# A weight home in the value tiles, and end states moved behind the output projection, in a hybrid decoder step

## The chip, the cores and the metric

The kernel runs on the 8 cores of one Trainium2 chip. Each core computes 64 of the 512 prompt positions (and up to 2 of the 8 sample rows); there is no exchange between the cores. The metric is the device time in microseconds of the slowest core.

## The reference

One layer of a decoder. The input is normed and multiplied by a matrix of 8 blocks of 1024 columns (q, forget, value, out gate, lru input, lru gate, gate a, gate b). Two token mixers run beside each other, a linear-attention one (HGRN2, 8 heads with a 128x128 state) and a gated recurrence (RG-LRU); their outputs pass two projections, are merged by sigmoid gates, projected and normed; a SwiGLU channel mixer follows. The states at the end are outputs too.

```python
o, S_new = _hgrn2(qh, kk, vh, logf, S0, chunk)
out_a = o.reshape(B, T, HG_VW) @ w_pa
out_b = (jax.nn.gelu(ly) * h) @ w_pb
merged = sigmoid(ga) * out_a + sigmoid(gb) * out_b
x = x + _rmsnorm(merged @ w_o, n_mix_post)
gate, up = jnp.split(_rmsnorm(x, n_ffn_pre) @ w_fi, 2, axis=-1)
x = x + _rmsnorm((silu(gate) * up) @ w_fo, n_ffn_post)
```

S_new of the prompt, for the last chunk, is the decayed start state plus keys times values: these are the **end states** of the change.

## The kernel before

All weights are cut into 77 **units** of 128 x 2048 float32 (1 MB), used in a fixed order: values 0 to 3, lru input and forget 4 to 11 (U_MAIN), q 12 to 15 (U_Q), lru gate 16 to 19 (U_LY), out gate 20 to 23 (U_OG), gate a 24 to 27 (U_GA), gate b 28 to 31 (U_GB), projection b 32 to 35 (U_PB), projection a 36 to 39 (U_PA), output 40 to 43 (U_WO), channel mixer 44 to 76 (U_FFN, two "in" units a chunk of 256 hidden columns and one "out" unit some chunks later; 11 chunks).

Each unit passes four engines. SyncE loads it into a **place** (`unit`, L360). ScalarE copies it, rounded, into `wh` (`high`, L464, two pieces of 1024 columns). VectorE subtracts that from the unit into `wl` (`low`, `make_low` at L294), from unit 14 to 43 without the first 320 columns, which GpSimd does. TensorE multiplies with three terms (L1386 for rows, L1558 for the mixer's out units), 12 matmuls of 512 columns a unit. `wh` and `wl` have 3 buffers: ScalarE takes unit u when TensorE is done with unit u-3 (`unit_used`). A place is free again when the low part of the unit in it is done (`lo_ready`).

The order of work on each engine is written out by hand: every engine walks over the units and after (or before) a unit does what the dictionary `side` holds for it. ScalarE and VectorE convert unit u+2 at unit u. So a function in `side` at U_PB+1 on VectorE comes after the low part of unit 35.

Places: three in `raw` (0 to 2); the window tiles in `late` (3, columns 4D to 6D, which later hold the mixed rows MM and the residual X1); the queries' tiles in `late` (4); two in `xt` (5, 6), the lru's. `_raw_places` (L80 on) gives each unit a place in a ring; `NEW_PLACES` says at which unit a place is first used, `WINDOW_LAST` after which the window is given up. Before, the window serves until unit 31, and places 6 and 4 come in at 35 and 36; 35 waits for `scan_done` of all eight blocks (the last scan, L978), 36 for `o_done`.

Around gate b the engines do this. TensorE, after unit 28: `turn_end_keys` (8 transposes, L1447) and `turn_gelu`; after 29 `out_heads` (L1460 to L1464); after 31 `end_states` (8 products, 16 matmuls, L1473); after 33 `turn_out` (L1393). ScalarE: `end_keys` (L667, two copies), `out_scales`, `gate_b` (L615; its rows free the bank of unit 32, `gb_rows`). VectorE: the last scans, `out_sums`, `out_rows`, at U_PB+1 `end_states` (L1098), then `out_low`, `branch_b`. GpSimd: at U_PB+4 it issues the loads of the sample rows XO and of both gains (L442, L443).

After unit 43 TensorE waits for the mix norm: squares (L694), sum, root, `mix_gain` and `residual` (L1135, L1144), turn (L1485), scale (L1150), high and low part (L702, L1156), and then unit 44. In the mixer VectorE does the low parts, per chunk `ffn_rows` (L1172, L1174) and `hidden_low` (L1184); TensorE turns the hidden rows (L1548).

Of the kernel before, what the change touches and what calls it, by code (L numbers as in the profile page):

```python
# [28 lines left out]
P = 128  # L29
D = 1024  # L30
KT = D // P
# [42 lines left out]
POOL_COLS = 320  # L74

OUTER0, SCORE0 = U_Q + 5, U_LY + 4
FIRST_PIECES = tuple((i * 512, (i + 1) * 512) for i in range(4))

PLACE_WINDOW, PLACE_QUERIES, PLACE_LRU = RAWS, RAWS + 1, (RAWS + 2, RAWS + 3)
NEW_PLACES = {U_Q + 4: PLACE_LRU[0], U_Q + 5: PLACE_WINDOW, U_PB + 3: PLACE_LRU[1], U_PB + 4: PLACE_QUERIES}
WINDOW_LAST = U_GA + 3


def _raw_places():
# [9 lines left out]


RAW_PLACES = _raw_places()


def raw_uses(u):
# [57 lines left out]
def decoder(nc, wts, w0_in, xt_in, xo_in, prm_in, gw_in, later_in, first_in, gains_in, ident_in, masks_in, shg_in,  # L159
            y_out, hg_p, hg_s, tail_out):  # L160
    with ExitStack() as ctx:
# [71 lines left out]
        def lt(i, n=D):  # L233
            return late[:, i * D:i * D + n]
# [5 lines left out]
        QZ = late[:, 10 * D:10 * D + NH * NS * M].rearrange("p (h b t) -> p h b t", h=NH, b=NS)  # L240
        VBD = conv_mem[0:NS, 0:2 * D].rearrange("p (h b v) -> p h b v", h=NH, b=NS)
        KROW = lt(7)[0:NS]
        KTOK2 = lt(4)
        XO, GPOST, GFIN = V[0:M, 0, :], V[0:M, 1, :], V[0:M, 2, :]
        r_own, r_half, r_mix, r_ffn, r_ffnh, r_fin, r_ffn2 = (rr[0:M, i:i + 1] for i in range(7))

        def PRM(c):
# [30 lines left out]
        def tots(b):  # L278
            return tot[:, TOFF[b]:TOFF[b] + NH * OWN // b]

        def raw_unit(u):
            s = RAW_PLACES[u][0]
            if s < RAWS:
                return raw[:, s]
            if s in PLACE_LRU:
                return xt[:, 4 * W * PLACE_LRU.index(s):][:, 0:UNITW]
            return late[:, (4 if s == PLACE_WINDOW else 9) * D:][:, 0:UNITW]

        def raw_in(eng, u):
# [57 lines left out]
        @block.sync  # L347
        def _(eng):
            def unit(u):

                place, before = RAW_PLACES[u]
                if before is not None:
                    eng.wait_ge(E(f"lo_ready{before % PARTS}"), low_count(before))
                elif place in PLACE_LRU:
                    eng.wait_ge(E("scan_done"), KT - 2 * (place == PLACE_LRU[0]))
                elif place == PLACE_WINDOW:
                    used(eng, U_Q - 1)
                elif place == PLACE_QUERIES:
                    eng.wait_ge(E("o_done"), 1)
                eng.dma_start(raw_unit(u), wts[u - 1]).then_inc(E(f"raw_in{place}"), 16)  # L360

            eng.dma_start(prm[:], prm_in).then_inc(E("prm_in"), 16)
            for k in range(KT):
                eng.dma_start(XT[:, k], xt_in[k]).then_inc(E(f"x_in{k}"), 16)
                if k < len(FIRST_PIECES):
                    c0, c1 = FIRST_PIECES[k]
                    eng.dma_start(raw[:, 0, c0:c1], w0_in[k]).then_inc(E(f"first_in{k}"), 16)
            unit(1)
            unit(2)
            eng.dma_start(ident[:], ident_in).then_inc(E("id_in"), 16)  # L370
            eng.dma_start(later[:], later_in).then_inc(E("later_in"), 16)
            eng.dma_start(first[:], first_in).then_inc(E("first_col_in"), 16)
            unit(3)
            eng.dma_start(gw[:], gw_in).then_inc(E("gw_in"), 16)
            eng.dma_start(KO[:, 0:MASKW // NH], masks_in).then_inc(E("masks_in"), 16)
            for u in range(4, NU):
                unit(u)
                if u == U_Q + 4:

                    eng.wait_ge(E("gates_done"), KT)  # L380
                    eng.dma_start(SS, shg_in).then_inc(E("ss_in"), 16)

            for hf in range(2):
                eng.wait_ge(E("y_ready"), hf + 1)
                eng.dma_start(y_out[:, hf * 512:(hf + 1) * 512], row_half(TB_, hf)).then_inc(E("y_out"), 16)
            eng.wait_ge(E("y_out"), 16 * 2)

        @block.gpsimd
        def _(eng):
# [42 lines left out]
            for u in range(U_Q + 2, U_FFN):  # L432
                low(u)
                if u == U_LY + 3:

                    used(eng, U_Q - 1)
                    eng.wait_ge(E("s0_evac"), 2)
                    eng.memset(QZ, 0.0).then_inc(E("qz_zeroed"), 1)
                if u == U_PB + 4:

                    eng.wait_ge(E("so_done"), 1)
                    eng.dma_start(XO, xo_in).then_inc(E("xo_in"), 16)  # L442
                    eng.dma_start(V[0:M, 1:3, :], gains_in).then_inc(E("gains_in"), 16)  # L443


            eng.wait_ge(E("h_ready"), KT)
# [12 lines left out]
        def _(eng):  # L459
# [283 lines left out]
            def warm_tanh():  # L743
# [5 lines left out]
                    U_LY + 4: [lambda: gelu_rows(1)], U_LY + 5: [lambda: gelu_tanh(1), own_values],  # L749
                    U_OG + 2: [lambda: out_gate(0)], U_OG + 4: [lambda: out_gate(1)],  # L750
                    U_GA + 2: [lambda: gate_a(0), lambda: decay(KT - 2)], U_GA + 3: [lambda: decay(KT - 1)],
                    U_GA + 4: [lambda: gate_a(1), lambda: roots(KT // 2 - 1)], U_GB + 1: [end_keys],
                    U_GB + 2: [lambda: hidden(KT - 2), lambda: hidden(KT - 1), out_squares],
                    U_GB + 3: [gated_high, out_scales, lambda: gate_b(0)], U_GB + 4: [lambda: gate_b(1)],
                    U_PB + 2: [out_high],
# [40 lines left out]
        def _(eng):  # L796
# [296 lines left out]
            def end_states():  # L1093

                eng.wait_ge(E("so_done"), 1)
                eng.wait_ge(E("o_done"), 1)
                for h in range(NH):
                    o = stt(S0[:, h], S0[:, h], tots(OWN)[:, h:h + 1], banks[2 + h // 4][:, (h % 4) * P:(h % 4 + 1) * P], MUL, ADD)  # L1098
                o.then_inc(E("send_ready"), 1)

            def turned_low(half, bank, high_signal, value, dst, scale, signal):
# [8 lines left out]
            def branch_b(hf):  # L1110
                rows_done(eng, U_PB, hf)
                eng.wait_ge(E("gb_rows"), 2)
                stt(row_half(MM, hf), row_half(GBT, hf), 1.0, banks[hf][0:M], ADD, MUL).then_inc(E(f"row_free{hf}"), 1)

            def branch_a(hf):
# [14 lines left out]
            def mix_gain(hf):  # L1130

                eng.wait_ge(E("xo_in"), 16)
                eng.wait_ge(E("gains_in"), 16)
                eng.wait_ge(E("mix_sums"), hf + 1)
                tt(row_half(X1, hf), banks[hf][0:M], row_half(GPOST, hf), MUL).then_inc(E(f"row_free{hf}"), 1)  # L1135

# [57 lines left out]
            for i in range(SLOTS):  # L1194
# [4 lines left out]
                    U_OG + 3: [lambda: out_gate(0)], U_OG + 4: [lambda: out_gate(1)],  # L1199
                    U_GA + 3: [lambda: variance(KT - 2)], U_GB: [lambda: variance(KT - 1)],  # L1200
                    U_GB + 1: [lambda: recurrences(KT // 2 - 1)],
                    U_GB + 2: [gated_hidden, out_sums, gated_low], U_PB + 1: [end_states],
                    U_PB + 2: [out_low, lambda: branch_b(0)], U_PB + 4: [lambda: branch_b(1)],
                    U_PA + 2: [lambda: branch_a(0)], U_PA + 3: [lambda: mixed_low(0)], U_PA + 4: [lambda: branch_a(1)],
                    U_WO + 1: [lambda: mixed_low(1)],
# [26 lines left out]
            for u in range(U_FFN, NU):  # L1232
                if u == chunk_end(NFC - 1) + 1:
                    ffn_rows(NFC - 1)
                low(u + 2)
                if u == U_FFN:
                    ffn_scales()
                for c in range(NFC):
                    if u == turn_after(c) + 1:
                        hidden_low(c)  # L1240
                    if u == chunk_end(c) + 1 and c < NFC - 1:
                        ffn_rows(c)
            for hf in range(2):
                eng.wait_ge(E("fin_sums"), hf + 1)
                if hf:
                    tt(ssq[0:M, 4:5], ssq[0:M, 4:5], ssq[0:M, 5:6], ADD).then_inc(E("fin_sum"), 1)
                ch.link(tt(row_half(TB_, hf), banks[4 + hf][0:M], row_half(GFIN, hf), MUL))
# [8 lines left out]
        def _(eng):  # L1256
# [184 lines left out]
                head_turn(GEL, 2, "gt_done")  # L1441

            def turn_end_keys():
                eng.wait_ge(E("d_level"), LEVELS)
                eng.wait_ge(E("ss_ready"), 4)
                for h in range(NH):
                    o = eng.transpose(banks[6 + h // 4][0:OWN, (h % 4) * P:(h % 4 + 1) * P], head_keys(h), ident[:])  # L1447
                o.then_inc(E("kst_done"), 1)
# [18 lines left out]

            def end_states():
                eng.wait_ge(E("ktok_ready"), 1)

                eng.wait_ge(E("gg_ready"), 2)
                for h in range(NH):
                    o = mm(banks[2 + h // 4][:, (h % 4) * P:(h % 4 + 1) * P], KTOK2[0:OWN, cs(h)], V[0:OWN, 3, cs(h)],  # L1473
                           start=True, stop=True)
                o.then_inc(E("so_done"), 1)

            def turn_out():
                eng.wait_ge(E("o_ready"), 2)
                eng.wait_ge(E("ktok_ready"), 1)
                head_turn(TB_, 6, "ot_done", per_half=True)  # L1480

            def turn_half(src, ready, value, half, signal):
# [16 lines left out]
            for i in range(SLOTS):  # L1499
# [2 lines left out]


            side = {U_Q + 1: [lambda: slot(SLOTS)], U_Q + 2: [lambda: slot(SLOTS + 1)], U_Q + 3: [turn_sample_keys],
                    U_Q + 4: [lambda: slot(SLOTS + 2)], U_LY + 2: [turn_queries], U_GB: [turn_end_keys, turn_gelu], U_GB + 1: [out_heads], U_GB + 3: [end_states], U_PB + 1: [turn_out],
                    U_PA + 2: [lambda: turn_mixed(0)], U_WO: [lambda: turn_mixed(1)]}
            for p in range(NH // 2):
                side.setdefault(OUTER0 + p, []).append(lambda p=p: outer(p))
# [20 lines left out]
            for part in range(2):  # L1529
                for hf in range(2):  # L1530
# [2 lines left out]
                         start=part == 0, stop=part == 1)  # L1533
                    after(u)

            for half in range(2):
                eng.wait_ge(E("ml_ready"), 2)
                turn_half(X1, "x1_ready", half + 1, half, "x1t_done")
# [156 lines left out]
```

## Time and profile before

| | us |
|---|---|
| runs | 407.7, 409.0, 429.0 |
| median | 409.0 |
| profiled execution | 408.2 |
| its span (slowest core, 1) | 406.2 |
| spans of the eight cores | 399.4 to 406.2 |
| TensorE busy | 376.2 (93%) |
| VectorE busy | 336.8 (83%) |
| ScalarE busy | 259.8 (64%) |
| GpSimd busy | 84.5 (21%) |

The time runs from launch to the end of the slowest core, the span from its first to its last instruction; the rest, 2.0 us, lies around it. Times in rows are microseconds from the start of the core's span. The granted clock is TensorE's, as a share of 2.4 GHz: 1.00 is 2.4 GHz, 0.50 is 1.2 GHz.

### The profile page before, as it was taken

How to read it: one execution, taken by the hardware profiler on the slowest of the kernel's cores; microseconds unless marked ns; L12 is line 12 of the kernel's file. 1: busy time of each engine (PE TensorE's matmuls, PEld its weight loads, DVE VectorE, ACT ScalarE, POOL GpSimd, SP SyncE). 2: the span in 40 equal slices, each digit the busy share in tenths (PEclk: the TensorE clock that was granted, in tenths of full speed). 3: DMA queues.
4: the chain of work that ended last, by engine and by line, in shares of the span. 5: the costliest groups of instructions: out<-in, count | busy, mean ns of one | idle time of the engine just before them, and what ended most of it. 6: DMA issues, size and time to landing. Idle time of an engine off the chain costs nothing. (4 is left out here: it accounts for less than half of the span.)

```text
span 406.2 us, 5103 instructions; the slowest of 8 cores (399.4 to 406.2 us)
## 1 busy us (share of the span) xinstructions
PE 376.2 (93%) x1816; PEld 265.6 (65%) x1816; DVE 336.8 (83%) x527; ACT 259.8 (64%) x358; POOL 84.5 (21%) x101
## 2 busy tenths in 40 slices
PE   2989999999999999989999999899569999999994
PEld 2868878888888888755566677555335555556562
DVE  3798416699799799699999969997868999999992
ACT  4774441574563763388786767863678787787881
POOL 0009000101001002135737513691500000000010
PEclk9999999999999999999999999999897999999998
DMA  7994522202222020599887562999998999999970
GB/s 202 317 312 136 200 105 104 103 23 95 92 104 79 26 103 2 178 319 315 263 271 234 182 223 98 307 324 270 362 335 284 316 344 347 343 336 350 358 298 31
DMA packets 14371, 88.25 MB, mean 217 GB/s; under 512 B 1906, under 2 KB 2290, under 8 KB 4168
## 3 DMA queue, kind: packets, MB, share of 16 engines
q1 hardware_dynamic: 13834, 85.50, 62.5%
q0 software_dynamic: 512, 2.43, 1.8%
q8 instruction: 14, 0.23, 0.2%
q14 instruction: 11, 0.09, 0.1%
HBM read 86.03 MB, written 1.89 MB: 216 GB/s over the span
## 5 line engine op out<-in xcount | busy, mean ns | idle before, releaser
L294 DVE TENSOR_TENSOR wl<-raw,wh 128x1024 fp32r<-128x1024 f32 (+2 forms) x100 | 112.9, 1167 | 24.6 <-ACT wh L464 24.3
L464 ACT ACTIVATE wh<-raw 128x1024 fp32r<-128x1024 f32 (+1 forms) x100 | 98.6, 1033 | 47.7 <-PE bank L1326 22.7
L1386 PE MATMUL bank<-wh,turned 128*66 128x512 f32 x272 | 88.5, 407 | 3.3 <-issue 1.1
L1386 PEld LDWEIGHTS bank<-wh,turned 128*66 128x66 f32 x272 | 37.9, 142 | 29.7 <-issue 4.8
L1386 PE MATMUL bank<-wl,turned 128*66 128x512 f32 x136 | 54.8, 403 | 0.0
L1326 PE MATMUL bank<-xgh,wh 128*128 128x512 f32 x128 | 52.2, 408 | 0.0
L1326 PE MATMUL bank<-xgh,wl 128*128 128x512 f32 x128 | 49.9, 390 | 0.0
L1326 PE MATMUL bank<-xgl,wh 128*128 128x512 f32 x128 | 49.9, 390 | 0.0
L294 DVE TENSOR_TENSOR wl<-xt,wh 128x1024 fp32r<-128x1024 f32 (+1 forms) x36 | 42.2, 1205 | 8.2 <-ACT wh L464 8.0
L294 POOL TENSOR_TENSOR wl<-raw,wh 128x320 fp32r<-128x320 f32 x17 | 36.3, 2134 | 52.7 <-ACT wh L464 52.7
L464 ACT ACTIVATE wh<-xt 128x1024 fp32r<-128x1024 f32 x36 | 36.1, 1050 | 14.5 <-PE bank L1386 8.9
L1386 PE MATMUL bank<-wh,xoh 128*66 128x512 f32 x80 | 32.6, 407 | 2.0 <-DVE wl L294 2.0
L1386 PE MATMUL bank<-wh,xol 128*66 128x512 f32 x80 | 31.6, 394 | 0.0
L1386 PE MATMUL bank<-wl,xoh 128*66 128x512 f32 x80 | 31.5, 393 | 0.0
L1386 PEld LDWEIGHTS bank<-wl,turned 128*66 128x66 f32 x136 | 19.3, 142 | 13.7 <-issue 1.6
L1326 PEld LDWEIGHTS bank<-xgh,wl 128*128 128x128 f32 x128 | 24.0, 188 | 5.2
L1326 PEld LDWEIGHTS bank<-xgl,wh 128*128 128x128 f32 x128 | 24.1, 188 | 5.0 <-issue 0.2
L1326 PEld LDWEIGHTS bank<-xgh,wh 128*128 128x128 f32 x128 | 24.1, 188 | 5.0 <-issue 0.2
L424 POOL COPY tail<-conv_mem 128x3 f32<-128x3 f32 x8 | 4.7, 586 | 106.8 <-DVE conv_mem L931 92.1
L464 ACT ACTIVATE wh<-late 128x1024 fp32r<-128x1024 f32 x20 | 20.0, 1050 | 6.6 <-PE bank L1386 5.8
L294 DVE TENSOR_TENSOR wl<-late,wh 128x1024 fp32r<-128x1024 f32 (+1 forms) x20 | 22.5, 1161 | 1.1 <-ACT wh L464 1.0
L1271 PE MATMUL bank<-wh,xgh 128*128 128x512 f32 x32 | 13.9, 436 | 9.1 <-DVE wl L294 9.1
(246 smaller groups left out, 664.0 us busy)
## 6 DMA issues: line engine op xcount, KB each, us to landing
raw<-in_wts SPq DMA_DIRECT2D x48, 1024.0 KB, 8.3
xt<-in_wts SPq DMA_DIRECT2D x18, 1024.0 KB, 10.0
late<-in_wts SPq DMA_DIRECT2D x10, 1024.0 KB, 10.3
xt<-in_xt SPq DMA_DIRECT2D x8, 256.0 KB, 8.1
raw<-in_w SPq DMA_DIRECT2D x4, 256.0 KB, 6.0
gw<-in_gw SPq DMA_DIRECT2D x1, 1024.0 KB, 16.7
gw<-in_shg SPq DMA_DIRECT2D x1, 1024.0 KB, 7.4
out_hg_s<-gw POOLq DMA_DIRECT2D x1, 1024.0 KB, 4.4
```

The costliest lines, as they stand in the source:

```text
L294: return eng.tensor_tensor(wl[:, u % PARTS, c0:c1], raw_unit(u)[:, c0:c1], wh[:, u % PARTS, c0:c1].bitcast(F32), SUB)
L424: cp(tail[:, n, 3:6], xp[:, SEQ:SEQ + CW - 1])
L464: act(wh[:, u % PARTS, c0:c1], raw_unit(u)[:, c0:c1], AF.Copy).then_inc(E("hi_ready"), 1)
L1271: o = mm(banks[4 * hf + t], x[:, k, cols], w[:, kk * 512:(kk + 1) * 512], start=k == 0 and n == 0, stop=k == KT - 1 and n == 2)
L1326: o = mm(main_bank(i), w[:, cols], x[:, k], start=k == 0 and n == 0, stop=k == KT - 1 and n == 2)
L1386: o = mm(bank[0:M], x[:, k], w[:, kk * width:(kk + 1) * width], start=start and kk == 0 and n == 0, stop=stop and kk == 3 and n == 2)
```

## The change

The first two value tiles `V[:, 0:2]`, whose last readers are the start states and the sample's block values, become a place (7) from unit 23 on (U_LY+7). The window keeps its place up to unit 34 instead of 31; places 6 and 4 come in at 39 and 40. XO and the gains move to other tiles and are loaded at U_OG+2 and U_GB+4. The end keys are turned after unit 36 (into banks 6 and 7, after `out_low`), their products follow unit 43, and VectorE adds them in the mixer, after the low part of unit 53. Branch b waits for the low part of the window's last unit.

```diff
+END_STATES = U_FFN + 7
-NEW_PLACES = {U_Q + 4: PLACE_LRU[0], U_Q + 5: PLACE_WINDOW, U_PB + 3: PLACE_LRU[1], U_PB + 4: PLACE_QUERIES}
-WINDOW_LAST = U_GA + 3
+PLACE_WINDOW, PLACE_QUERIES, PLACE_LRU, PLACE_VALUES = RAWS, RAWS + 1, (RAWS + 2, RAWS + 3), RAWS + 4
+NEW_PLACES = {U_Q + 4: PLACE_LRU[0], U_Q + 5: PLACE_WINDOW, U_LY + 7: PLACE_VALUES, U_PA + 3: PLACE_LRU[1],
+              U_PA + 4: PLACE_QUERIES}
+WINDOW_LAST = U_PB + 3
...
+WINDOW_ENDS = max(u for u in range(NU) if RAW_PLACES[u][0] == PLACE_WINDOW)
...
-        KTOK2 = lt(4)
-        XO, GPOST, GFIN = V[0:M, 0, :], V[0:M, 1, :], V[0:M, 2, :]
+        KTOK2 = lt(7)
+        XO, GPOST, GFIN = vv[:].rearrange("p s t -> p (s t)")[0:M, 0:D], GEL, V[0:M, 2, :]
...
+            if s == PLACE_VALUES:
+                return V[:, 0:2].rearrange("p a v -> p (a v)")
...
+                elif place == PLACE_VALUES:
+                    eng.wait_ge(E("s0_done"), NH)
+                    eng.wait_ge(E("vbd_ready"), 1)
...
-                if u == U_PB + 4:
-                    eng.wait_ge(E("so_done"), 1)
+                if u == U_OG + 2:
+                    eng.wait_ge(E("h_ready"), KT - 2)
+                    eng.wait_ge(E("s0_done"), NH)
                     eng.dma_start(XO, xo_in).then_inc(E("xo_in"), 16)
-                    eng.dma_start(V[0:M, 1:3, :], gains_in).then_inc(E("gains_in"), 16)
+                    eng.dma_start(GFIN, gains_in[:, 1]).then_inc(E("gfin_in"), 16)
+                if u == U_GB + 4:
+                    eng.wait_ge(E("gt_done"), 1)
+                    eng.dma_start(GPOST, gains_in[:, 0]).then_inc(E("gpost_in"), 16)
...
-                    ... U_GB + 1: [end_keys],
+                    ... U_PA + 1: [end_keys],
...
             def end_states():
                 eng.wait_ge(E("so_done"), 1)
-                eng.wait_ge(E("o_done"), 1)
                 for h in range(NH):
-                    o = stt(S0[:, h], S0[:, h], tots(OWN)[:, h:h + 1], banks[2 + h // 4][...], MUL, ADD)
+                    o = stt(S0[:, h], S0[:, h], tots(OWN)[:, h:h + 1], banks[6 + h // 4][...], MUL, ADD)
...
             def branch_b(hf):
                 rows_done(eng, U_PB, hf)
                 eng.wait_ge(E("gb_rows"), 2)
+                if hf == 0:
+                    eng.wait_ge(E(f"lo_ready{WINDOW_ENDS % PARTS}"), low_count(WINDOW_ENDS))
...
-                    U_GB + 2: [gated_hidden, out_sums, gated_low], U_PB + 1: [end_states],
+                    U_GB + 2: [gated_hidden, out_sums, gated_low],
...
                 low(u + 2)
+                if u == END_STATES:
+                    end_states()
...
             def turn_end_keys():
-                eng.wait_ge(E("d_level"), LEVELS)
-                eng.wait_ge(E("ss_ready"), 4)
+                eng.wait_ge(E("ol_ready"), 2)
...
             def end_states():
                 eng.wait_ge(E("ktok_ready"), 1)
-                eng.wait_ge(E("gg_ready"), 2)
                 for h in range(NH):
-                    o = mm(banks[2 + h // 4][...], KTOK2[0:OWN, cs(h)], V[0:OWN, 3, cs(h)],
+                    o = mm(banks[6 + h // 4][...], KTOK2[0:OWN, cs(h)], V[0:OWN, 3, cs(h)],
...
-            side = {... U_GB: [turn_end_keys, turn_gelu], U_GB + 1: [out_heads], U_GB + 3: [end_states], U_PB + 1: [turn_out],
+            side = {... U_GB: [turn_gelu], U_GB + 1: [out_heads], U_PB + 1: [turn_out], U_PA: [turn_end_keys],
...
+            end_states()
             for half in range(2):
                 eng.wait_ge(E("ml_ready"), 2)
                 turn_half(X1, "x1_ready", half + 1, half, "x1t_done")
```

## Rows read from the trace of the kernel before

**Rows 1.** Spans of the cores, with the mean granted clock.
```profile
core 1: 406.2 us, clock 0.983
...
core 4: 399.4 us, clock 0.990
```

**Rows 2.** Chain that ended last, core 4, then core 0 (start, us, what).
```profile
263.41 14.06 PE bank L1386 x60
...
283.73 8.31 PE bank L1386 x36
...
256.35 4.54 PE bank L1386 x12
```

**Rows 3.** The same chain of core 1, units 39 to 76.
```profile
279.75 5.56 PE bank L1386 x24
...
289.72 0.54 PE bank L1485 x4
290.26 9.81 PE bank L1386 x36
...
304.57 13.97 PE bank L1386 x48
...
332.83 2.79 PE gra L1558 x12
...
392.06 8.31 PE gra L1558 x36
```

**Rows 4.** Timeline, TensorE, core 1 (start, us, what, count, idle before).
```profile
254.10 2.05 PE L1473 MATMUL bank<-V,late 64*128 64x128 f32 x16
257.28 0.65 PE L1386 MATMUL bank<-wh,turned 128*66 128x512 f32 x2 [1.13 <-issue]
...
263.24 0.66 PE L1393 MATMUL gix<-ident,late 66*128 66x66 f32 x8
265.01 0.67 PE L1386 MATMUL bank<-wh,turned 128*66 128x512 f32 x2 [1.12 <-POOL wl L294]
```

**Rows 5.** Timeline, ScalarE, core 1: the high part of unit 41.
```profile
284.38 2.00 ACT L464 ACTIVATE wh<-xt 128x1024 fp32r<-128x1024 f32 x2 [4.19 <-DMA xt<-in_wts]
```

**Rows 6.** Timeline, SyncE's queue, core 1: units 34, 35 and 41 go out.
```profile
240.93 0.33 SPq L360 DMA_DIRECT2D raw<-in_wts  x1
251.15 0.33 SPq L360 DMA_DIRECT2D xt<-in_wts  x1
...
265.82 0.33 SPq L360 DMA_DIRECT2D xt<-in_wts  x1
```

**Rows 7.** Windows, core 1: length, busy by engine, clock, DMA share, GB/s.
```profile
241.00:251.00 10.00, 10.00 (x76) 8.41 (x75) 7.70 (x11) 6.07 (x8) 3.23 (x2) 1.00 0.32 116
...
260.00:284.00 24.00, 22.46 (x105) 13.23 (x105) 20.71 (x30) 13.19 (x15) 15.67 (x9) 1.00 1.00 301
```

**Rows 8.** Windows, core 0 at unit 32, then core 1 at unit 44.
```profile
256.50:260.00 3.50, 3.50 (x9) 1.83 (x9) 3.47 (x5) 2.21 (x3) 2.73 (x1) 0.51 0.99 295
...
304.50:310.50 6.00, 5.92 (x14) 3.33 (x15) 5.10 (x7) 5.44 (x11) 0.00 (x0) 0.50 0.77 270
```

**Rows 9.** Groups by line (busy, mean ns, idle), then the tile S, core 1.
```profile
L1447 PE MATMUL gix<-ident,KO 128*64 128x128 f32 x8 | 1.0, 272 | 0.0
...
L1098 DVE SCALAR_TENSOR_TENSOR S<-S,tot,bank x8: 336/336/339, 264.2 to 266.0; 128x128 f32<-128x128 f32 x8
```

**Rows 10.** Timeline, ScalarE, core 1: the first gate rows of gate b.
```profile
256.50 0.68 ACT L615 ACTIVATE late<-bank,rr 66x512 f32<-66x512 f32 x1
```

**Rows 11.** Timeline, VectorE, core 1: the low part of unit 54.
```profile
331.11 2.36 DVE L294 TENSOR_TENSOR wl<-late,wh 128x1024 fp32r<-128x1024 f32 x2
```

**Rows 12.** Waits of ScalarE, core 2, from 296 to 400 (us in total, times, longest).
```profile
ACT wh L464 <- DMA raw<-in_wts: 8.0, 8, 1.6
```

**Rows 13.** Timeline, GpSimd, core 1, unit 34; its parts from raw (min/median/max ns).
```profile
258.20 6.76 POOL L294 TENSOR_TENSOR wl<-raw,wh 128x320 fp32r<-128x320 f32 x1 [3.92 <-ACT wh L464]
...
L294 POOL TENSOR_TENSOR wl<-raw,wh x17: 872/1567/7388, 167.1 to 277.7; 128x320 fp32r<-128x320 f32 x17
```

More of the change, by code:

```diff
@@ L76 @@
 OUTER0, SCORE0 = U_Q + 5, U_LY + 4
+END_STATES = U_FFN + 7
 FIRST_PIECES = tuple((i * 512, (i + 1) * 512) for i in range(4))
-PLACE_WINDOW, PLACE_QUERIES, PLACE_LRU = RAWS, RAWS + 1, (RAWS + 2, RAWS + 3)
-NEW_PLACES = {U_Q + 4: PLACE_LRU[0], U_Q + 5: PLACE_WINDOW, U_PB + 3: PLACE_LRU[1], U_PB + 4: PLACE_QUERIES}
-WINDOW_LAST = U_GA + 3
+PLACE_WINDOW, PLACE_QUERIES, PLACE_LRU, PLACE_VALUES = RAWS, RAWS + 1, (RAWS + 2, RAWS + 3), RAWS + 4
+NEW_PLACES = {U_Q + 4: PLACE_LRU[0], U_Q + 5: PLACE_WINDOW, U_LY + 7: PLACE_VALUES, U_PA + 3: PLACE_LRU[1],
+              U_PA + 4: PLACE_QUERIES}
+WINDOW_LAST = U_PB + 3
 def _raw_places():
@@ L751, in _ @@
                     U_GA + 2: [lambda: gate_a(0), lambda: decay(KT - 2)], U_GA + 3: [lambda: decay(KT - 1)],
-                    U_GA + 4: [lambda: gate_a(1), lambda: roots(KT // 2 - 1)], U_GB + 1: [end_keys],
+                    U_GA + 4: [lambda: gate_a(1), lambda: roots(KT // 2 - 1)], U_PA + 1: [end_keys],
                     U_GB + 2: [lambda: hidden(KT - 2), lambda: hidden(KT - 1), out_squares],
@@ L1095, in end_states @@
                 eng.wait_ge(E("so_done"), 1)
-                eng.wait_ge(E("o_done"), 1)
                 for h in range(NH):
-                    o = stt(S0[:, h], S0[:, h], tots(OWN)[:, h:h + 1], banks[2 + h // 4][:, (h % 4) * P:(h % 4 + 1) * P], MUL, ADD)
+                    o = stt(S0[:, h], S0[:, h], tots(OWN)[:, h:h + 1], banks[6 + h // 4][:, (h % 4) * P:(h % 4 + 1) * P], MUL, ADD)
                 o.then_inc(E("send_ready"), 1)
@@ L1132, in mix_gain @@
                 eng.wait_ge(E("xo_in"), 16)
-                eng.wait_ge(E("gains_in"), 16)
+                eng.wait_ge(E("gpost_in"), 16)
                 eng.wait_ge(E("mix_sums"), hf + 1)
@@ L1242, in _ @@
                         ffn_rows(c)
+            eng.wait_ge(E("gfin_in"), 16)
             for hf in range(2):
@@ L1469, in end_states @@
                 eng.wait_ge(E("ktok_ready"), 1)
-                eng.wait_ge(E("gg_ready"), 2)
                 for h in range(NH):
-                    o = mm(banks[2 + h // 4][:, (h % 4) * P:(h % 4 + 1) * P], KTOK2[0:OWN, cs(h)], V[0:OWN, 3, cs(h)],
+                    o = mm(banks[6 + h // 4][:, (h % 4) * P:(h % 4 + 1) * P], KTOK2[0:OWN, cs(h)], V[0:OWN, 3, cs(h)],
                            start=True, stop=True)
@@ L1478, in turn_out @@
                 eng.wait_ge(E("o_ready"), 2)
-                eng.wait_ge(E("ktok_ready"), 1)
                 head_turn(TB_, 6, "ot_done", per_half=True)
@@ L1504, in _ @@
             side = {U_Q + 1: [lambda: slot(SLOTS)], U_Q + 2: [lambda: slot(SLOTS + 1)], U_Q + 3: [turn_sample_keys],
-                    U_Q + 4: [lambda: slot(SLOTS + 2)], U_LY + 2: [turn_queries], U_GB: [turn_end_keys, turn_gelu], U_GB + 1: [out_heads], U_GB + 3: [end_states], U_PB + 1: [turn_out],
+                    U_Q + 4: [lambda: slot(SLOTS + 2)], U_LY + 2: [turn_queries], U_GB: [turn_gelu], U_GB + 1: [out_heads], U_PB + 1: [turn_out], U_PA: [turn_end_keys],
                     U_PA + 2: [lambda: turn_mixed(0)], U_WO: [lambda: turn_mixed(1)]}
```

## The prediction

> **What bounds the kernel now.** Read first the spans of the cores, then the chain of work that ended last on the slowest core, and last the timelines of the places that this chain names. The profiled execution took 408.2 us, 2.0 more than the span of its slowest core. Core 1 sets it at 406.2; core 4 has 399.4 [rows 1]. So the question is what core 1 does that core 4 does not.
>
> A unit is 1 MB of weights: it is loaded, split by ScalarE into its high part, by VectorE (and GpSimd, first 320 columns) into its low part, and used by 12 matmuls in 2.77 us at full clock (8.31 for 36) [rows 2]. From unit 34 on, TensorE of core 4 never waits for a weight: 263.41 to 292.04, 28.63 us for units 34 to 43 [rows 2]. Core 1 needs 265.01 to 300.07, 35.06 us, for the same work [rows 3, 4]. Its ScalarE sat idle 4.19 us for the transfer of unit 41 [rows 5]; behind it the low part of 41, a branch sum and the second turn of the mixed rows are late, TensorE stands still from 285.3 to 289.7 [rows 3], and comes back at the lower clock: 9.81 us for 36 matmuls, 1.50 more than 8.31 [rows 2, 3]. The two make 5.9 of the 6.43 us.
>
> Why is unit 41 late? SyncE issues the loads in order. It issued unit 34 at 240.93 and unit 35 only at 251.15 [rows 6]: the place of 35 was new and waited for the last scan. Meanwhile the DMA engines were 32% busy, and from 260 on 100% at 301 GB/s [rows 7]; unit 41 went out at 265.82 and landed at 284.4 [rows 5, 6]. The bytes were asked for ten microseconds too late, into a queue that was then full.
>
> After unit 43 comes a wait for the mix norm of 4.5 us (300.07 to 304.57), then the channel mixer, TensorE without a stop until 400.37, 95.8 us [rows 3]. Its first 48 matmuls take 13.97 instead of 11.1: 6 us at a granted clock of 0.50, the 1.2 GHz level [rows 3, 8]. Then 5.8 us of tail.
>
> **The change, part by part**, for core 1.
>
> *Homes for the weights.* Today the distance from a unit to the one whose place it takes is 5 up to unit 31, then 4, then 6 with two places opened at 35 and 36. By the new table it is 6 from unit 24 on and 7 from 42 on. Unit 35 now waits for unit 29 and unit 36 for unit 30, whose low parts are done by 240.93 (today it is unit 34 that waits for unit 30, and it goes out then [rows 6]), so the DMA engines can take them while they are 32% busy [rows 7]; 37 waits for 31, one unit later. Against 251.15 that puts over 2 MB ahead. The sample rows and gains (0.79 MB, issued by GpSimd at 269, on top of the full queue) also go out much earlier. Together some 2.8 MB or, at 301 GB/s, 9 us of the queue [rows 7]. Unit 41 was 4.2 us late, so it lands 5 us before it is wanted. Its wait goes, and with it the cold stretch that it caused: the stage of units 34 to 43 takes what core 4 shows, 28.63 for 35.06: **-6.4**. Bounds: 0, if transfers of core 1 stay behind, and -6.43. I take -6.4, as the margin is as large as the wait. What is late next there is TensorE itself.
>
> *End keys* (8 transposes, 1.04 us with the gap, row of 1.0 [rows 9]) leave the place ahead of unit 29 and go behind unit 36. The old place was worth nothing: unit 32 begins at 257.28, when ScalarE has written the gate rows (256.50 plus 0.68) [rows 4, 10], whose inputs come down VectorE's chain of scan and sums. The new one is in the stretch where TensorE never waits: **+1.0**, bounds 0 and +1.1. The two copies on ScalarE (1.1 us) go into its idle time behind the high part of unit 39, which TensorE's transposes themselves lengthen: 0, at most +1.1.
>
> *End states, TensorE* (16 small matmuls, 2.05 us with their gaps) leave the place ahead of unit 32 [rows 4]. This is no gain either: unit 32 waits for the same gate rows. But TensorE now stands idle from 253.0 (254.1 less the transposes) to 257.28, 4.3 us, where it stood 1.1. Core 0 shows what less than that does: with the 2.05 us of small matmuls and a 1.15 us gap, its next 3.5 us were granted 0.51 and unit 32 took 4.54 [rows 2, 8]. I expect this on every core. Unit 33 could begin at 260.41 anyway for its low part, and unit 34 waited until 265.01 for GpSimd [rows 4], so part is covered: one cold stretch of 3.5 us gives 257.28 + 4.54 + 2.78 + 0.66 (turn) = 265.3, +0.3; a long one, such as the 6 us at 0.50 behind the mix norm [rows 8], gives 257.28 + 5.56 + 3.0 + 0.66 = 266.5, +1.5; none at all, and GpSimd in time, gives 263.9, -1.1. I take **+0.9**, between the two cold ones, since an idle of 4.3 us is like the 4.5 us of the mix norm.
>
> The Trainium skill ("TensorE: Matmul & The Clock Gate", The HAM clock gate) says that the throttled clock is the default and that activity lifts it, so filling a wait should keep the clock. By that rule alone the end states in the mix norm's wait would save up to the 2.85 us that the first four units lose; core 0 speaks against it: its clock fell right after these same matmuls and a short gap [rows 8].
>
> *End states, in the wait for the mix norm.* They take 2.05 of the first 2.4 us before the turned residual can start: 0 on the path. If the clock stays up, the mixer's first units gain up to 2.85.
>
> *End states, VectorE* (8 operations of 336 ns, 264.2 to 266.3 [rows 9]) leave a place where the next operation waits for ScalarE's unit 36 and 37, and TensorE for itself: 0, bounds -1 (core 0's chain passed through them) and 0. They go behind the low part of unit 53 in the mixer. There VectorE has no idle time: the low part of 54 ended at 333.47 and TensorE wanted it at 335.62 [rows 3, 11], 2.15 us of slack against 2.14 added. So at today's clock it just fits: 0. And it caps the clock's gain: the low part of 54 is then there 31.0 us after the mixer's start (up to 0.4 less), while a TensorE that never went cold would want it after 28.2. The mixer takes 95.2 to 95.8 us whatever the clock does: I take **-0.3**.
>
> *New waits.* Branch b waits for the low part of unit 34, which TensorE waited for itself before it; the final gain's wait is for a load issued at unit 22; the output transfers on GpSimd's queue wait for the last unit's weights, long after the end states. The place of unit 23 waits for an operation that VectorE does at unit 15, eight units before 23 is used, and what is queued behind it on SyncE is as little pressed. GpSimd's DMA issues (1.3 us) move into its idle time of 2 us or more per unit there. All 0.
>
> **Sum**: -6.4 + 1.0 + 0.9 - 0.3 = -4.8, from 408.2 to 403.4. Core 1 begins unit 32 about 1 us behind the others, so it should still be the slowest, though another core with two cold stretches may match it. The median of the runs shown is 409.0 and the profiled one 0.8 below; the others were 407.7 and 429.0. I leave the sum nearly as it is: **403.5 us**.
>
> **Rivals.**
> *A. Clock kept, slack found.* The filler holds the clock and VectorE catches up; unit 34 begins at 263.9. Then -6.4 + 1.0 - 1.1 - 2.0 = -8.5: 399.7. For it: two thirds of the wait are now filled. Against it: core 0's clock, and VectorE's missing idle time.
> *B. It does not do what it says.* ScalarE of core 2 waits 8.0 us in all, eight times, for weights of the places in raw alone, behind the mix norm [rows 12]; if the queue is bound by bytes, one more home brings nothing, the stall of core 1 only moves, and the added transposes stay: 408.2 + 1.0 + 0 to -1 = 408.7. Against it: the 32% in 241 to 251 [rows 7].
> *C. Slower: VectorE at unit 54.* If the clock stays up or ScalarE is late, the 2.14 us of end states stall TensorE at unit 54; if it goes cold there again, 3.0 more (6 us at 0.50 [rows 8]). With a long cold stretch at unit 32: -6.4 + 1.0 + 1.5 + 2.1 + 3.0 = +1.2: 409.4. It decides from the point where the low part of 54 is over a microsecond late. Against it: the slack of 2.15, if the clock stays low at first.
> *D. GpSimd starved.* GpSimd's part of unit 34 took 6.76 us, though the same size is done in 0.87 elsewhere, and ended at 264.96 [rows 13], 0.8 after VectorE had turned from low parts to the end states at 264.2 [rows 9]. Take these away and it may have to sit out the next low part too, 2.0 us: unit 34 at 267.0 instead of 265.9, +1.1: 404.6. Against it: with unit 32 cold, ScalarE's unit 35 is late and VectorE idles ahead of it, which lets GpSimd in. The Trainium skill ("SBUF — State Buffer", SBUF: two separate sides) has this as a lock that an operation of VectorE with two SBUF inputs and one of GpSimd hold in turn; the 6.76 us agree.
>
> **How the numbers follow.** Forecast 0.65, A 0.13, B 0.09, C 0.05, D 0.08. The range runs from A's end to the foot of B: 399.5 to 408.0. Two per cent, about what a measurement of this kernel can tell, is 8.2 us: under 400.8 are A and the lucky edge of the forecast, 0.17; above 417 only what no case here reaches, 0.03; within, 0.80.
>
> **What would show it.** Right: core 1's ScalarE waits under 1 us for weights between 275 and 300; SyncE issues unit 35 before 243; TensorE idle 4 us ahead of unit 32 and a clock near 0.5 behind it; units 34 to 43 in 29.7 us with 8 transposes among them; the mixer 95 to 96 us, with VectorE without a gap until unit 54. Wrong: a DMA wait that still ends last at unit 41 or later (B); a mixer of 93 us (A) or over 98 (C); GpSimd's part of unit 34 ending last again, past 266 (D).

## The result, and the profile after

The changed kernel takes 401.75 us (median of 5 runs, 401.35 the least), the kernel before, run beside it, 407.71. The ratio is 0.9854, 95% interval 0.9829 to 0.988: 1.5% faster. The interval leaves out 1, but the step is less than the 2% that the forecast took for a clear difference. Runs in which the cores of one die ran at a clearly lower clock (429.0 and 441.99 us here) are left out of every ratio. The profiled execution took 401.35 us with a span of 399.6; 403.5 had been forecast.

Spans of the cores after:

```profile
core 1: 398.6 us, clock 0.988
...
core 6: 399.6 us, clock 0.985
```

Core 1, the slowest before [rows 1], lost 7.6 us and is now one of the quick ones; the eight cores lie within 1.1 us of each other, where core 1 and core 4 alone were 6.8 apart. The chain of core 1, to be laid beside [rows 3]:

```profile
255.16 0.69 ACT late L628
255.94 7.25 PE bank L1403 x24
263.19 0.50 PE gix L1410 x8
263.69 8.30 PE bank L1403 x36
271.99 0.87 PE gix L1463 x8
272.86 5.55 PE bank L1403 x24
...
284.62 8.32 PE bank L1403 x36
...
304.31 4.63 DVE wl L299 x4
...
323.42 2.07 DVE S L1110 x8
325.48 2.28 DVE wl L299 x2
327.81 5.78 PE bank L1403 x24
...
384.48 8.31 PE gra L1572 x36
```

Unit 32 still begins when ScalarE has written the gate rows. From 263.69 TensorE runs through to 292.94, all 36 last matmuls at full clock (8.32, not 9.81), with the eight transposes of the end keys (0.87) in the middle. Then, new, the chain of the mixer's first third runs over VectorE: low parts, the moved end states at 323.42, unit 54 at 327.81, and from there TensorE alone.

SyncE's queue of core 1, and two stretches of its windows, for [rows 6, 7]:

```profile
234.43 0.33 SPq L368 DMA_DIRECT2D V<-in_wts  x1
239.46 12.60 SPq L368 DMA_DIRECT2D raw<-in_wts  x3
252.10 0.51 SPq L368 DMA_DIRECT2D xt<-in_wts  x1
252.66 0.43 SPq L368 DMA_DIRECT2D late<-in_wts  x1
259.06 0.33 SPq L368 DMA_DIRECT2D xt<-in_wts  x1
```

```profile
241.00:251.00 10.00, 10.00 (x66) 7.48 (x65) 8.24 (x9) 5.88 (x10) 3.54 (x3) 1.00 0.69 220
...
298.00:304.00 6.00, 6.00 (x23) 3.48 (x22) 5.36 (x8) 5.75 (x11) 0.00 (x0) 0.82 0.41 143
```

Unit 35 (the V place) goes out at 234.43 for 251.15, and unit 41 (the xt issue at 259.06) for 265.82. In 241 to 251 the DMA engines are 69% busy, where it was 32%. In 298 to 304 they are 41% busy: here nothing waits for bytes, the places are full. ScalarE's waits on core 1 between 290 and 396 name no transfer any more, and none does on any of the eight cores from 258 on; the longest is for TensorE:

```profile
ACT wh L477 <- PE bank L1403: 13.9, 18, 1.5
```

### The profile page after: what moved, and what is told of

Read it like the earlier page. It is cut to its first block and busy times, and to the rows that moved or that the text cites. A ratio compares the mean times of both kernels' runs of the same rounds, so it can differ in the third digit from the quotient of the medians.

```text
span 399.6 us, 5103 instructions; the slowest of 8 cores (398.5 to 399.6 us)
## 1 busy us (share of the span) xinstructions
PE 374.7 (94%) x1816; PEld 264.8 (66%) x1816; DVE 337.1 (84%) x527; ACT 259.9 (65%) x358; POOL 85.6 (21%) x102
## 5 line engine op out<-in xcount | busy, mean ns | idle before, releaser
L299 DVE TENSOR_TENSOR wl<-raw,wh 128x1024 fp32r<-128x1024 f32 (+2 forms) x88 | 101.0, 1184 | 25.4 <-ACT wh L477 25.1
L477 ACT ACTIVATE wh<-raw 128x1024 fp32r<-128x1024 f32 (+1 forms) x88 | 86.6, 1033 | 45.5 <-PE bank L1343 22.5
L299 POOL TENSOR_TENSOR wl<-raw,wh 128x320 fp32r<-128x320 f32 x15 | 32.3, 2152 | 46.5 <-ACT wh L477 46.5
L299 DVE TENSOR_TENSOR wl<-xt,wh 128x1024 fp32r<-128x1024 f32 (+1 forms) x32 | 36.9, 1188 | 0.5 <-ACT wh L477 0.4
L477 ACT ACTIVATE wh<-xt 128x1024 fp32r<-128x1024 f32 x32 | 32.1, 1052 | 6.7 <-PE bank L1403 5.5
L1403 PEld LDWEIGHTS bank<-wl,turned 128*66 128x66 f32 x136 | 19.3, 142 | 13.7 <-issue 1.6
```

Of the source, the lines that this page charges most:

```text
L299: return eng.tensor_tensor(wl[:, u % PARTS, c0:c1], raw_unit(u)[:, c0:c1], wh[:, u % PARTS, c0:c1].bitcast(F32), SUB)
L477: act(wh[:, u % PARTS, c0:c1], raw_unit(u)[:, c0:c1], AF.Copy).then_inc(E("hi_ready"), 1)
L1403: o = mm(bank[0:M], x[:, k], w[:, kk * width:(kk + 1) * width], start=start and kk == 0 and n == 0, stop=stop and kk == 3 and n == 2)
```

## The experiments

Twelve runs in three batches, each batch on one chip beside the kernel before: e1 to e4 on one, e5 to e8 on the second, e9 to e12 on the third. e5 is the change itself, and e1 and e12 are the same kernel. Ratios of different batches are compared with care, as the kernel before has a median of 406.35, 409.36 and 408.87 us in them. Three theories stood at the start. **H**: the places and the early small loads give the gain, because they end the waits for weights; the end keys and end states are neutral. **S**: moving the end states gives it. **V**: VectorE, with the end states in the mixer, sets the mixer, so a better place for them would save up to 2 us. Where two lengths are compared across kernels below, "stage" is units 34 to 43 and "mixer" units 44 to 76, read from TensorE's timeline in one way for all kernels; read so, the change's stage is 29.26 and its mixer 95.36 on core 1, and an undisturbed stage of the kernel before is 28.45. A "cold stretch" is the time for which the granted clock of TensorE is at 0.50, the 1.2 GHz level, behind a wait, read from windows of 1 us.

### Which part of the change gives the time

**Homes alone (e1, e12)**: places and loads of the change; end keys and end states where they were before, on both engines. The edit against the change (two small tiles also move):

```diff
-            side = {... U_GB: [turn_gelu], U_GB + 1: [out_heads], ... U_PA: [turn_end_keys],
+            side = {... U_GB: [turn_end_keys, turn_gelu], U_GB + 1: [out_heads], U_GB + 3: [end_states], ...
...
-                if u == END_STATES:
-                    end_states()
...
-                    U_GB + 2: [gated_hidden, out_sums, gated_low],
+                    U_GB + 2: [gated_hidden, out_sums, gated_low], U_PB + 1: [end_states],
```

> Homes and early loads of the change; end keys and end states where they were before the change. Theory H (the gain is the weights that core 1 waited for): ScalarE of core 1 no longer waits for unit 41, units 34 to 43 take 28.6 us as on core 4 before, the mixer 95.8. 401 to 402.5 us, 0.984 to 0.987 of before; without the 0.87 us of transposes in the full stretch it may even be a little under the whole change. Theory S (the gain is the end states in the mix norm's wait, by TensorE's clock): this part alone gives at most a third, above 405.

Ratio 0.9877 (0.9842 to 0.9911). The stage is 28.4 us on every core.

> The homes and the early small loads alone once more, on the same chip as the versions above: end keys and end states where they were. If moving the end states is worth nothing, the ratio is that of the whole change, 0.983 to 0.988 with its interval, and the slowest core's stage of units 34 to 43 takes 28.5 us. If the move matters, it is 0.989 or more.

Ratio 0.9839 (0.9824 to 0.9854), 402.36 us; five stages of 28.4 us, three of 29.3; the three are those cores (2, 4, 7) whose granted clock fell at unit 32. No difference from the whole change is shown: 0.9877 and 0.9839 lie on either side of its 0.9854, on other chips.

**States alone (e2)**: end keys and states moved as in the change, old table of places and old load times (the edit of these times is left out here).

```diff
-NEW_PLACES = {..., U_LY + 7: PLACE_VALUES, U_PA + 3: PLACE_LRU[1], U_PA + 4: PLACE_QUERIES}
+NEW_PLACES = {..., U_PB + 3: PLACE_LRU[1], U_PB + 4: PLACE_QUERIES}
-WINDOW_LAST = U_PB + 3
+WINDOW_LAST = U_GA + 3
```

> End keys and end states moved as in the change; homes of the weights and the times of the loads as before the change. Theory H: the wait for unit 41 stays on the slowest core, the moved transposes add 0.9: 407.5 to 409, 1.000 to 1.003. Theory S: 402 to 404, 0.986 to 0.991.

Ratio 1.0015 (0.9984 to 1.0046): nothing. The stall of [rows 5] is there on cores 0, 2 and 5, with stages of 32.7 to 33.3 us. Chain of core 5 (one transfer, 16.78 us from its issue, and TensorE cold behind it), and ScalarE's row:

```profile
266.36 16.78 DMA xt<-in_wts
...
289.27 9.55 PE bank L1403 x36
```

```profile
283.16 2.01 ACT L477 ACTIVATE wh<-xt 128x1024 fp32r<-128x1024 f32 x2 [2.12 <-DMA xt<-in_wts]
```

S is out, H holds. H has two halves, which were taken one by one.

**Early loads alone (e3)**: the kernel before, with XO and the gains in the change's kind of tiles and loaded at U_OG+2 and U_GB+4.

> The kernel before with one edit: sample rows and gains (0.79 MB) go out at units 22 and 32 instead of 36, into other tiles. They are 2.6 us of a queue at 301 GB/s. Theory H: the 4.2 us wait of core 1 shrinks to about 1.6, and with it the cold stretch may go: 403.5 to 405.5, 0.990 to 0.995. If these bytes do not matter: 407 to 408.

Ratio 0.9923 (0.9893 to 0.9952). The stall of unit 41 is gone, but in the mixer weights are still late. Waits of ScalarE, core 4, 294 to 396:

```profile
ACT wh L469 <- DMA raw<-in_wts: 6.3, 8, 1.4
ACT wh L469 <- DMA xt<-in_wts: 4.4, 4, 1.6
...
ACT wh L469 <- DMA late<-in_wts: 1.7, 2, 0.9
```

**Places without early loads (e4)**: the change, with XO and the gains loaded at U_PB+4 as before.

> The change with one edit: sample rows and gains go out at unit 36, as before the change. Theory H: of the 5 us of margin at unit 41 some 2.4 are left, no wait: 401.5 to 402.3, as the change. If the early loads carry the gain: 404 or more.

Ratio 0.9911 (0.9877 to 0.9945), and no wait for weights from 258 on, on any core. Its 402.57 us are 0.3 over what theory H had expected. On this chip, then, the early loads alone give 0.8%, the places alone (with the end states moved) 0.9%, and both without the moved end states 1.2% (e1). This does not show that the early loads add anything once the places are there: stage by stage e4 is the change, with 29.3 us for units 34 to 43 on all eight cores and a mixer of 95.3 on seven. What differs is ahead of unit 34, where four cores of e4 and two of the change had a cold stretch of over 5 us. The change itself was not run on this chip.

**The window kept, without the home in the value tiles (e9)**:

```diff
-NEW_PLACES = {U_Q + 4: ..., U_Q + 5: ..., U_LY + 7: PLACE_VALUES, U_PA + 3: ..., U_PA + 4: ...}
+NEW_PLACES = {U_Q + 4: ..., U_Q + 5: ..., U_PA + 3: ..., U_PA + 4: ...}
```

> The change without the home in the value tiles: the window is still kept until unit 34 and the other two places come in at 39 and 40, so unit 35 no longer waits for the last scan, but the distance between two users of a place stays 5 until then instead of 6. Theory one (the early issue of unit 35 and the early small loads are what matters, the ring needs no depth): ScalarE waits under 1 us for any unit, units 34 to 43 in 29.3 us on every core, ratio 0.984 to 0.989. Theory two (the depth is needed): one or more cores wait 1 us or more for a unit between 36 and 43 or in the mixer, the slowest stage is over 30 us, ratio 0.990 to 1.000.

Ratio 0.9988 (0.9968 to 1.0008): the whole gain is gone, although the small loads are early. Theory two holds. SyncE's queue of core 7, then its windows, and the same window of the change, core 7:

```profile
232.56 9.05 SPq L368 DMA_DIRECT2D raw<-in_wts  x3
247.19 0.33 SPq L368 DMA_DIRECT2D xt<-in_wts  x1
260.87 3.01 SPq L368 DMA_DIRECT2D raw<-in_wts  x2
263.93 0.43 SPq L368 DMA_DIRECT2D xt<-in_wts  x1
264.40 0.43 SPq L368 DMA_DIRECT2D late<-in_wts  x1
```

```profile
254.00:261.00 7.00, 3.23 (x9) 1.91 (x10) 6.90 (x11) 6.03 (x8) 3.07 (x2) 0.76 0.01 2
```

```profile
254.00:261.00 7.00, 5.18 (x13) 2.88 (x14) 6.74 (x10) 4.17 (x5) 4.26 (x1) 0.51 0.99 288
```

Unit 35 goes out early, as wanted. But without the eighth place the short distance only moves: unit 37 takes the place of unit 33, whose low part VectorE does only behind the last scans and the rows of the linear-attention output:

```profile
258.83 3.95 DVE L299 TENSOR_TENSOR wl<-raw,wh 128x704 fp32r<-128x704 f32 x4
```

Of this row, the first two pieces are unit 33, done by 260.8. For 13.7 us (247.19 to 260.87) SyncE issues nothing; the two new places of units 39 and 40 stand empty behind unit 37 in the queue, and follow it at 263.93 and 264.40. The DMA engines move 2 GB/s where the change moves 288. ScalarE then waits for transfers again up to the end: 9.6, 9.1 and 2.9 us in three rows of its waits on core 7, and the mixer takes 97.3 to 100.1 us.

### Whether the moved steps cost anything

**The change once more (e5)**, on this chip, as a reference.

> The change itself, on this chip, as the measure for the three runs beside it: 401 to 402.5 us.

Ratio 0.9855 (0.9823 to 0.9888).

**End states behind unit 71 (e6)**: `END_STATES = U_FFN + 25` for `U_FFN + 7`, so VectorE adds them behind the low part of unit 71.

> The change with VectorE's end states behind the low part of unit 71 in the place of 53. Theory V (from unit 47 to 54 VectorE is without a gap and sets the mixer's length, so the 2.15 us of end states there take back what the clock gives in the mix norm's wait): TensorE waits for the low part of unit 54 no more, the mixer takes 93.5 to 94.5 us in the place of 95.3, 1 to 1.8 us less than the change. Theory C (the mixer's length is TensorE's alone): the same time as the change, within 0.3 us.

Ratio 0.9871 (0.983 to 0.9911), mixer 95.5 to 96.7: V's number missed. Chain of core 6:

```profile
297.94 13.98 PE bank L1403 x48
...
375.09 2.07 DVE S L1110 x8
```

At the mixer's start VectorE is off the chain, as V said, and TensorE, cold, is on it. But at 375.09 the end states come on the chain again: VectorE has too little slack in the last units either. Core 6 is one of two cores with a cold stretch of 6 us (mixer 96.6); the six others have 3.0 to 3.4 us of it and a mixer of 95.5, no better than the change's. So V was not refuted yet: this place may only be a bad one.

**End keys back (e7)**, turned ahead of unit 29 as before.

```diff
-              ... U_GB: [turn_gelu], ... U_PA: [turn_end_keys],
+              ... U_GB: [turn_end_keys, turn_gelu], ...
```

> The change with the end keys turned behind unit 28 and copied at unit 29 as before the change (keys in the gelu's tile, the post gain in the lru's); the end states' products stay in the mix norm's wait. The prediction's term of +1.0 for the new place says: 0.9 us less than the change, units 34 to 43 in 28.4 us. If the old place is on VectorE's or ScalarE's path by now: the same time or more.

Ratio 0.9832 (0.9803 to 0.9861). The stage goes from 29.26 to 28.71 on every core, 0.55 for the eight transposes; in the ratio this is inside the interval, so the 0.9 us expected of the whole is not shown. The 0.27 left to e1's 28.44 is a wait of TensorE for VectorE (L1136, 0.25 to 0.31) ahead of the turn of the mixed rows, which e1's cores don't have.

**Both (e8)**:

> Both edits, keys back and VectorE's end states behind unit 71. Theory V and the keys' term add up: 2 to 2.7 us less than the change, 399 to 400. If VectorE's first units in the mixer are the bound whatever follows them, only the 0.9 of the keys.

Ratio 0.9827 (0.9799 to 0.9856), 402.24 us where 399 to 400 was expected; stage 28.71, mixer 95.5 to 96.1. The keys' term came in part, V's not at all.

**End states where VectorE is idle (e10)**: end keys back, and the eight operations behind the last low part.

```diff
-                if u == END_STATES:
-                    end_states()
+            end_states()
             eng.wait_ge(E("gfin_in"), 16)
...
-            eng.wait_ge(E("send_ready"), 1)
...
             eng.dma_start(hg_s, SS).then_inc(E("out"), 16)
+            eng.dma_start(tail_out, tail[:]).then_inc(E("out"), 16)
+            eng.wait_ge(E("send_ready"), 1)
             eng.dma_start(hg_p, S0[:]).then_inc(E("out"), 16)
-            eng.dma_start(tail_out, tail[:]).then_inc(E("out"), 16)
```

> End keys where they stood before, and VectorE's eight end states behind the low part of the last unit, where it idles 3.75 us; the output transfer of the states goes last on GpSimd's queue. Theory VectorE (its end states cost 2.15 us wherever it is busy, and it sets the mixer until unit 54): the mixer takes 93.3 to 94.6 us for 95.35, ratio 0.977 to 0.981. Rival TensorE (the cold first 48 matmuls, 13 to 14 us for 11.1, set the mixer's start whatever VectorE does): the mixer stays at 95.0 to 96.0, ratio 0.982 to 0.986, as with the two kernels that had the end states behind unit 71. Third: the late output transfer shows in the tail, which is 5.9 us, as 6.5 or more.

The mixer takes 94.58 to 94.71 us on all eight cores, 0.75 less than in the change or in e7, which has the end keys in the same place as this run. Its chain is TensorE from end to end (core 0):

```profile
296.93 12.70 PE bank L1403 x48
309.63 0.21 PE bank L1564 x2
309.84 5.57 PE bank L1403 x24
...
383.19 8.31 PE gra L1574 x36
```

So the end states in the mixer did cost time, as V said, but 0.75 us and not 2.15: the length lies at the top edge of V's 93.3 to 94.6. The tail stays at 5.9. The ratio, 0.9839 (0.9819 to 0.9859), misses V's 0.977 to 0.981 and shows no gain: the homes alone have the same 0.9839 on this chip. They have their end states ahead of the mixer, in the old place, and their mixer takes 94.6 us too on four cores of e12.

This run holds a second trial, of the clock. On cores 1, 3 and 7 the clock did not fall behind the wait. Window and chain of core 1:

```profile
298.00:300.00 2.00, 2.00 (x10) 1.15 (x10) 1.51 (x3) 1.89 (x3) 0.00 (x0) 1.00 0.81 315
```

```profile
304.75 4.63 DVE wl L299 x4
...
310.81 5.58 PE bank L1403 x24
```

Its chain runs over VectorE's low parts, core 0's over the cold TensorE, and both have a mixer of 94.6. So with the clock up VectorE bounds the first chunk, at almost the length that the cold TensorE gives it.

**The wait filled (e11)**: e10 with five matmuls that nobody reads in the wait for the mix norm.

```diff
+            eng.wait_ge(E("hi_ready"), high_count(U_FFN, 1))
             for half in range(2):
+                for n in range((2, 0)[half]):
+                    mm(banks[4][0:M], Tb[1][0][:, n], wh[:, U_FFN % PARTS, 0:512], start=True, stop=True)
                 eng.wait_ge(E("ml_ready"), 2)
                 turn_half(X1, "x1_ready", half + 1, half, "x1t_done")
+            for n in range(3):
+                mm(banks[4][0:M], Tb[1][0][:, n], wh[:, U_FFN % PARTS, 0:512], start=True, stop=True)
```

> The same, and TensorE gets five matmuls of 512 columns that nobody reads in the wait for the mix norm, two behind the end states and three behind the turned residual, in gaps of 0.57 and 0.88 us. Theory clock: it stays at 1.00 from 298 on, the first 48 matmuls take 11.1 to 11.5 us, and the mixer 92.3 to 93.5, ratio 0.972 to 0.978. Rival one, VectorE: the clock stays up, but TensorE then waits for low parts, and the mixer is that of the kernel without the filler within 0.3 us. Rival two: the clock falls nevertheless for 3 us or more behind the wait, first 48 matmuls over 12.5 us, no gain.

Expected of the clock was a mixer of 92.3 to 93.5. Windows of core 0 for e10 and then e11, and e11's timeline of TensorE at unit 44:

```profile
298.00:300.00 2.00, 2.00 (x7) 1.01 (x6) 2.00 (x3) 2.00 (x5) 0.00 (x0) 0.51 0.45 164
```

```profile
298.00:300.00 2.00, 2.00 (x11) 1.14 (x10) 1.68 (x3) 2.00 (x3) 0.00 (x0) 1.00 0.74 295
```

```profile
297.63 0.64 PE L1403 MATMUL bank<-wh,turned 128*66 128x512 f32 x2 [0.19 <-DVE turned L1171]
...
301.08 0.68 PE L1403 MATMUL bank<-wh,turned 128*66 128x512 f32 x2 [0.49 <-DVE wl L299]
```

The clock stays at 1.00, the 2.4 GHz level, where it was 0.51; eleven matmuls begin in two microseconds for seven. And it is worth nothing: TensorE now waits 0.49 us for a low part at 301.08, and later for the chunk's hidden rows. Chain of e11, core 0:

```profile
304.49 4.63 DVE wl L299 x4
...
309.68 0.49 DVE late L1189
...
310.21 0.34 PE bank L1569 x2
310.56 5.57 PE bank L1403 x24
```

From unit 44's start to the 24 matmuls behind the first hidden rows it is 12.93 us (297.63 to 310.56), and 12.91 in e10 (296.93 to 309.84), with the clock down. Core 1 of e10, which kept its clock by itself, has the same 12.93 (297.88 to 310.81). The mixer is 94.6 to 94.8 on seven cores; on core 1 it is 95.77, where a transfer issued at 359.13 and landed at 377.04 came late. Rival one, VectorE, is right: with the clock up, VectorE bounds this stretch. Ratio 0.983 (0.9807 to 0.9853).

No version is shown to beat the change: the best ones (e7, e8, e10, e11, e12: 0.9827 to 0.9839) and the change (0.9854 and 0.9855) overlap in their intervals.

## Why the prediction was right, and where it was not

For core 1, with the same points read in both traces (start of units 32, 34 and 44, ends of units 43 and 76):

| part | before | after | difference | forecast |
|---|---|---|---|---|
| up to unit 32 | 257.28 | 255.94 | -1.34 | 0 |
| units 32, 33, turn | 7.73 | 7.56 | -0.17 | +0.9 |
| units 34 to 43 | 35.06 | 29.44 | -5.62 | -6.4 + 1.0 |
| wait for the mix norm | 4.50 | 4.51 | 0 | 0 |
| mixer | 95.80 | 95.34 | -0.46 | -0.3 |
| tail | 5.83 | 5.81 | 0 | 0 |

(Units 34 to 43 read here from the timeline's first row to the chain's end, 0.2 longer than the stage of the experiments.)

**Homes, -6.4: right in size, its reason only in part.** Unit 35 was forecast to go out before 243 and did at 234.43; ScalarE's waits for weights on core 1 are gone; the stage lost 5.62 for a forecast of 5.4 (homes and keys together). e2 shows that with the old places and loads the stall stays. e9 shows that the early unit 35 and the early small loads are not enough without the extra place. Here the prediction's reason was too simple: it put the ten microseconds that unit 35 waited for the scan first, and the deeper ring beside it. e9 has the first without the second, and gains nothing. An extra place with unit 35 still late was not tried. The early small loads, which the prediction counted as 0.79 of 2.8 MB, do 0.8% by themselves in the old ring (e3); beside the new places no run shows that they add anything (e4).

**End keys, +1.0: right kind, oversized.** The row is 0.87 and the stage 0.55 shorter without them (e7), as TensorE then waits some 0.3 for VectorE.

**Units 32 to 34, +0.9: this term missed on six cores of eight.** The fall of the clock was seen, on every core, as expected: TensorE was idle 4.14 us ahead of unit 32 and its clock fell behind it. Timeline and windows of core 1:

```profile
255.94 1.09 PE L1403 MATMUL bank<-wh,turned 128*66 128x512 f32 x2 [4.14 <-ACT late L628]
```

```profile
256.50:260.00 3.50, 3.50 (x11) 1.95 (x10) 3.50 (x5) 1.81 (x3) 3.13 (x1) 0.61 1.06 272
260.00:263.50 3.50, 3.50 (x23) 2.24 (x21) 2.79 (x3) 2.22 (x3) 3.25 (x2) 1.00 0.96 304
```

But it was back at full level before 260, so that 24 matmuls took 7.25 us, and GpSimd's part of unit 34 was in time:

```profile
256.87 4.84 POOL L299 TENSOR_TENSOR wl<-late,wh 128x320 fp32r<-128x320 f32 x1 [3.93 <-ACT wh L477]
```

It ended at 261.71 and held nobody up; before, the end of 264.96 held unit 34 [rows 13]. So the cold stretch did not come on top of the 7.73 us of before, it came in place of GpSimd's bound, and 7.56 is what was left. The trace of before has both cases already. There the granted clock fell at unit 32 on cores 0, 3, 5 and 6 only, GpSimd's part of unit 34 took 4.83, and unit 34 began 7.60 after unit 32; on cores 1, 2, 4 and 7 the clock stayed up, the part took 6.76 and unit 34 began 7.73 after. Core 1's window, and the start of unit 34 on core 0 (unit 32 began there at 256.35):

```profile
257.50:261.00 3.50, 3.32 (x15) 1.77 (x14) 3.47 (x5) 2.82 (x4) 2.80 (x1) 1.00 0.90 257
```

```profile
263.95 0.42 PE L1386 MATMUL bank<-wh,turned 128*66 128x512 f32 x1
```

The prediction took 4.54 from this core 0 and added up 7.98 for the short case, as it laid pieces end to end, two of which overlap the next by 0.2 us; then it leaned to the long case. The long case came on two cores: unit 34 began 8.77 us after unit 32 on core 6 and 8.35 on core 7, about the +0.9 of the forecast, and core 6 is the slowest core now. That core 1 would stay the slowest was wrong, that another with a long cold stretch might match it right.

**Up to unit 32, 0: no step of the change, and yet 1.34 us.** Core 1 had begun unit 32 at 257.28, over 1 us behind most others, and did not after. The same kernel, run again as e5, begins it between 256.2 and 261.0 (the last on core 4, which was at 256.23 in the trace above). It is scatter from one execution to the next, which a single trace of before can't tell from a property of core 1. Core 1's span came out 2.8 us under the forecast, 1.34 by this and 1.07 by the term before. Of the slowest core, 6, the gap is 1.8 us, and 1.6 of it is this start. The forecast could not have known it, and that both misses made it too slow, and none too fast, is chance.

**Mixer, -0.3: right, and mostly the reason too.** Low part and end states are on the chain until unit 54, and the mixer takes 95.3 us on all eight cores, with cold stretches of 2.8 to 3.4 us behind the wait, close to the forecast's length. It does not hold whatever the clock does: on the three cores of e5 with a cold stretch of 6 us the same mixer takes 95.9.

The filled wait of e11 is the trial of the rule that the prediction weighed. The rows show that matmuls in the wait keep the granted clock at 1.00. The Trainium skill ("TensorE: Matmul & The Clock Gate", The HAM clock gate) says that activity lifts the clock, and by that rule the trace agrees. The prediction let core 0 alone speak against that rule, which was too little. Behind the end states and their short gaps the clock falls on some cores and not on others. Ahead of unit 32, the four kernels that have them there (before, e1, e3, e12) kept 1.00 on 21 of 32 cores; the six with 4.1 us of idle time there in their place (the change, e2, e4, e5, e6, e9) on none of 48. Behind the wait for the mix norm the change's clock fell on all eight cores, for 2.8 to 3.4 us in place of the 6 us of [rows 8] (up to 6 us in e5); in e7 to e10 it did not fall at all on 10 of 32 cores. None of this moved the time much, as another engine stood right behind TensorE each time.

**The rivals.** A (clock kept, slack found) needs both; the change has neither, and e11 shows that with the clock kept the slack is still missing. B (the stall only moves) is false for the change, but it is just what e9 does. C did not come: TensorE waited 0.49 us for the low part of 54. D (GpSimd starved) is false by the row of 256.87. VectorE's end states are not what decides its length: it took 4.83 us on the cold cores of before, which have them in the old place, and 6.76 on core 2 of e7, which does not, and whose clock stayed up.

## What to carry to other kernels

In a ring of buffers that is issued in order, look for the shortest distance between two users of one place, and for what is queued behind it: an issue that is blocked there holds every free place behind it, and the price falls due some units later as a wait for a transfer (unit 35 was held back here, unit 41 was late). Keeping one place longer without adding another moved the hole in e9, so follow the table to its end. And before a step is moved "off the path", ask whether its engine sets a later stretch: the end states cost VectorE's side of the mixer 0.75 us at unit 53, 0.9 at unit 71, and nothing behind the last unit, where it is idle. Moving them did not help here: homes alone (e12) are as fast as any kernel with them moved. And look at all cores before taking a price from one: at unit 32 the clock fell on four cores of the trace of before and stayed up on the other four.

## What was not expected of the hardware

Keeping TensorE at 2.4 GHz through a wait was cheap (five matmuls of 512 columns, in gaps of 0.57 and 0.88 us) and brought 0.0 us, because with the clock up ScalarE and VectorE pace the first chunk, at the same 12.9 us as the cold TensorE did. And three small loads of 0.79 MB together, two of them issued 66 us and one 19 us earlier, were worth 0.8% of the kernel in the old ring (e3). They had fallen into a stretch in which the DMA engines were 100% busy [rows 7], which is the likely reason; other moments for them were not tried.
